# The squares of the RMS norms, moved from GpSimd to ScalarE and VectorE

## What was changed

ScalarE squares the half of `X` right behind its four scalings, for all norms but the first; VectorE adds the squares into `SSUM` right behind its four remainders. GpSimd keeps the first norm's squares alone. The counts on the semaphore `ssum` follow: four a norm instead of two.

```diff
@@ -655,6 +655,10 @@
                                          scale=COLS[:, gain(nu) + f:gain(nu) + f + 1])
                     if b % 2:
                         ins.then_inc(xg_hi, 1)
+                if nu:
+                    if half:
+                        act.wait_ge(ssum, 4 * nu)
+                    act.activation(SQ[:], X[:, 4 * half:4 * half + 4, :], ACT.Square).then_inc(ssum, 1)
 
             def norm_y(nu):
 
@@ -1039,6 +1043,14 @@
                     ins = dve.scalar_tensor_tensor(XGL[:, f, :], X[:, f, :], COLS[:, gain(nu) + f:gain(nu) + f + 1],
                                                    XGH[:, f, :].bitcast(F32), ALU.mult, ALU.subtract)
                 ins.then_inc(xg_lo, 1)
+                if nu:
+                    dve.wait_ge(ssum, 4 * nu - 1 + 2 * half)
+                    link(dve.tensor_tensor(SQ[:, 0:2, :], SQ[:, 0:2, :], SQ[:, 2:4, :], ALU.add))
+                    if half == 0:
+                        dve.tensor_tensor(SSUM[:, 0, :], SQ[:, 0, :], SQ[:, 1, :], ALU.add).then_inc(ssum, 1)
+                    else:
+                        link(dve.tensor_tensor(SQ[:, 0, :], SQ[:, 0, :], SQ[:, 1, :], ALU.add))
+                        dve.tensor_tensor(SSUM[:, 1, :], SSUM[:, 0, :], SQ[:, 0, :], ALU.add).then_inc(ssum, 1)
 
             def newton(out, v, y, t):
 
@@ -1630,7 +1642,7 @@
             for i in range(DEPTH):
                 la = i // 3
                 if i % 3 == 0:
-                    pool.wait_ge(ssum, 4 * i + 2)
+                    pool.wait_ge(ssum, 8 * i + 2)
                     pool.memset(WGP[:], 0.0).then_inc(fill_out, 1)
                     pool.wait_ge(fill_out, FILL[i])
                     pool.wait_ge(gsel_done, la + 1)
@@ -1679,11 +1691,6 @@
                     pool.tensor_tensor(CSS[:, 1, :], CSQ[:, 0, :], CSQ[:, 1, :], ALU.add).then_inc(css_out, 1)
                     pool.wait_ge(css_out, 2)
                     res = ST["co", i]
-                squares(2 * i + 1, 0, res.g0)
-                squares(2 * i + 1, 1, res.g0 + 1, ST["ff1", i].u0 + 6)
-                if i < DEPTH - 1:
-                    squares(2 * i + 2, 0, ST["ff2", i].g0)
-                    squares(2 * i + 2, 1, ST["ff2", i].g0 + 1, ST[("bqkv", "dq", "up")[i % 3], i + 1].u0 + 6)
 
 
         @block.tensor
@@ -1730,7 +1737,7 @@
 
             def stat(nu, evacuated):
 
-                pe.wait_ge(ssum, 2 * nu + 2)
+                pe.wait_ge(ssum, 4 * nu + 2)
                 pe.wait_ge(group_out, evacuated)
                 for c in range(2):
                     ins = mm(PS[:, 6 + c, T:T + T // 2], ONES[:], SSUM[:, 1, c * T // 2:(c + 1) * T // 2])
@@ -1752,7 +1759,7 @@
                 for tb, t0, n in TBS:
                     if tb == 2:
                         ins.then_inc(yo_done, 1)
-                        pe.wait_ge(ssum, 4 * DEPTH + half + 1)
+                        pe.wait_ge(ssum, 8 * DEPTH - 2 + half + 1)
                         for x, c0, m in TBS:
                             ins = mm(PS[0:m, 3, x:x + 1], YQ[:, 4 * half, c0:c0 + m], ONES[:, 0:1],
                                      half == 0 and x == 0, half == 1, skip_group_check=True)
```

## The program it belongs to

```python
def _rmsnorm(x, g):
    xf = x.astype(jnp.float32)
    y = xf * lax.rsqrt(jnp.mean(xf * xf, axis=-1, keepdims=True) + EPS)
    return (y * g.astype(jnp.float32)).astype(x.dtype)
...
    for i in range(DEPTH):
        h = _rmsnorm(x, norm_mix[i])
        # y = mixer i % 3 of h
        x = x + y
        x = x + _sq_relu_mlp(_rmsnorm(x, norm_mlp[i]), w_ff1[i], w_ff2[i])
    return (_rmsnorm(x, norm_final), ...)
```

## Baseline

| | |
|---|---|
| time, median of 3 runs | 1848.71 us (1847.6 to 1855.51) |
| the profiled execution | 1852.62 us, span 1850.8 us, granted TensorE clock 0.992 |
| PE (TensorE) busy | 1801.2 us, 97%, 13571 matmuls |
| DVE (VectorE) busy | 1143.0 us, 62% |
| ACT (ScalarE) busy | 867.6 us, 47% |
| POOL (GpSimd) busy | 169.0 us, 9% |
| chain that ended last | PE 89%, DVE 7%, ACT 3%, issue 1% |

### Profiler output for the unedited kernel

How to read it: one execution, slowest core, us unless ns; L and a number is a source line. 1 busy time by engine, 2 the same in 40 slices (tenths; PEclk the granted TensorE clock), 3 DMA queues, 4 the chain that set the end, 5 groups by cost and what they waited for, 6 DMA issues and landing times.

```text
span 1850.8 us, 34743 instructions
## 1 busy us (share of the span) xinstructions
PE 1801.2 (97%) x13571; PEld 1671.0 (90%) x13571; DVE 1143.0 (62%) x1843; ACT 867.6 (47%) x1463; POOL 169.0 (9%) x116
## 2 busy tenths in 40 slices
PE   7999999999999999999999999999999999999997
PEld 6999855999999989999987799999999865999997
DVE  5886567666556545664576676555887557665543
ACT  4565322455444375554445555544555422455543
POOL 2000122110011001000120020011000023110000
PEclk9999999999999999999999999999999999999998
DMA  4556323555555614555533155555565513555552
GB/s 147 171 164 171 121 92 125 194 150 169 167 164 168 192 61 140 160 159 170 166 108 118 40 155 170 160 169 161 152 160 182 154 58 137 182 154 167 170 163 90
DMA packets 155885, 272.98 MB, mean 147 GB/s; under 512 B 22693, under 2 KB 28274, under 8 KB 155770
## 3 DMA queue, kind: packets, MB, share of 16 engines
q1 hardware_dynamic: 155770, 271.37, 47.4%
HBM read 250.55 MB, written 20.78 MB: 147 GB/s over the span
## 4 chain that ended last, share of the span: by engine, by line
PE 89%; DVE 7%; ACT 3%; issue 1%; POOL 0%; DMA 0%; SPq 0%; ACTq 0%; DVEq 0%; POOLq 0%
PE PS L1692 87%; PE PS L1697 2%; DVE WLO L1020 1%; ACT PB L917 1%; DVE HL L1314 1%; DVE C L1263 0%; DMA XIN<-in_x_sample_dram 0%; DVE TMP L1560 0%; ACT TMP L968 0%; DVE KG L1227 0%; ACT WHI L640 0%; DVE KG L1228 0%; DVE NT L1046 0%; DVE NT L1045 0%; DVE NV L1051 0%
## 5 line engine op out<-in xcount | busy, mean ns | idle before, releaser
L1020 DVE TENSOR_TENSOR WLO<-RAWT,WHI 128x512 fp32r<-128x512 f32 (+1 forms) x904 | 642.4, 728 | 494.5 <-ACT WHI L640 492.5
L640 ACT ACTIVATE WHI<-RAWT 128x512 fp32r<-128x512 f32 (+1 forms) x904 | 553.9, 625 | 648.4 <-PE PS L1692 647.8
L1692 PE MATMUL PS<-XGH,WHI 128*128 128x288 f32 x1776 | 527.7, 297 | 12.8 <-DVE WLO L1020 12.7
L1692 PE MATMUL PS<-HH,WHI 128*128 128x288 f32 (+1 forms) x1792 | 528.0, 295 | 4.0 <-issue 4.0
L1692 PE MATMUL PS<-HH,WLO 128*128 128x288 f32 (+1 forms) x1792 | 528.7, 295 | 0.0
L1692 PE MATMUL PS<-HL,WHI 128*128 128x288 f32 (+1 forms) x1792 | 527.6, 294 | 0.0
L1692 PE MATMUL PS<-XGH,WLO 128*128 128x288 f32 x1776 | 525.1, 296 | 0.0
L1692 PE MATMUL PS<-XGL,WHI 128*128 128x288 f32 x1776 | 524.1, 295 | 0.0
L1692 PEld LDWEIGHTS PS<-XGH,WHI 128*128 128x128 f32 x1776 | 333.9, 188 | 18.5 <-DVE WLO L1020 15.3
L1692 PEld LDWEIGHTS PS<-HH,WHI 128*128 128x128 f32 x1792 | 336.1, 188 | 6.8 <-issue 6.6
L1692 PEld LDWEIGHTS PS<-HH,WLO 128*128 128x128 f32 x1792 | 336.1, 188 | 0.0
(11 more groups left out here) (349 smaller groups left out, 1456.9 us busy)
## 6 DMA issues: line engine op xcount, KB each, us to landing
RAWT<-in_w_ff_dram SPq DMA_DIRECT2D x256, 512.0 KB, 3.7
RAWT<-in_a_w_up_dram SPq DMA_DIRECT2D x64, 512.0 KB, 3.9
RAWT<-in_a_w_down_dram SPq DMA_DIRECT2D x32, 512.0 KB, 3.7
RAWT<-in_b_w_qkv_dram SPq DMA_DIRECT2D x24, 512.0 KB, 3.8
RAWT<-in_a_w_q_dram SPq DMA_DIRECT2D x16, 512.0 KB, 3.6
RAWT<-in_a_w_k_dram SPq DMA_DIRECT2D x16, 512.0 KB, 4.0
RAWT<-in_a_w_v_dram SPq DMA_DIRECT2D x16, 512.0 KB, 3.8
C<-in_state_mlstm_C_dram SPq DMA_DIRECT2D x8, 1024.0 KB, 5.7
```

Source lines behind the costliest of these rows:

```text
L640: act.activation(hi, raw, ACT.Copy).then_inc(weight_hi, 1)
L1020: dve.tensor_tensor(lo, raw, hi, ALU.subtract).then_inc(weight_lo, 1)
L1692: return pe.matmul(out, lhsT, rhs, start=start, stop=stop, **kw)
```

## On the chip

The edit hardly moved the run time (+0.38%).

| | before | after |
|---|---|---|
| time, median of 7 runs each | 1852.08 us | 1857.64 us (1856.83 to 1862.18) |
| ratio after to before | | 1.0038, 95% interval 1.0024 to 1.0052 |
| span of the profiled execution | 1850.8 us | 1855.9 us |

A forecast was written before the change was run, and what follows sets the result against it. The prediction took TensorE, busy for 97% of the span, to bound the kernel. It summed 4 us in second halves, 3 us in first halves and nothing in layer 2's short stage to plus 7 us: 1856 us, range 1850 to 1862.

The forecast's parts named there:

- same: The outcome that the kernel's time stays the same: chance 0.62, against 0.34 for slower and 0.04 for faster.
- Second halves: Hand-over of the second half: fifth weight remainder ends at 378.85, TensorE wants it at 378.2; 0.65 us, six stages, 4 us.
- First halves: Hand-over of the first half: remainder ends at 356.4, seventh unit wanted at about 356.0; 0.45 us, seven times, 3 us.
- Layer 2's short stage: Fifth unit comes about 2 us later and the 1.8 us wait before layer 2's statistics goes: nothing in sum.
- The other side: VectorE, freed of GpSimd's contention, keeps every unit on time; only the 1.8 us wait counts: 1846 us.

## Review

### Why the prediction was right

The main cause of the measured 0.38%: at each hand-over of half the residual to the next stage, two for each norm behind the first, the additions stand on VectorE ahead of the remainder of the next weight, and in the first halves ScalarE's square has already delayed VectorE by about 1 us. TensorE, busy for 97% of the span, waits at thirteen places, 7 x 0.40 + 6 x 0.65 us. With the square alone moved, and the additions left to GpSimd and made late, the ratio was 0.9991 (0.9981 to 1.0001) and all thirteen waits were gone; with VectorE's work alone and no square, the six second halves kept 0.46 us each and the first halves nothing. Put behind the eighth remainder of the group instead, the same additions on VectorE made the kernel not slower at all: ratio 0.9986 (0.9974 to 0.9997).

- **Sum and time.** The prediction said 7 us more, 1856 us, and gave "same" the largest chance, 0.62. Measured: ratio 1.0038, or 7.0 us, with 4.4 to 9.6 as the interval. That the time itself, 1857.64 us, came within 2 us is in part luck: the kernel before took 1852.08 us in this comparison, 3.4 us over the 1848.71 that the prediction started from, and the medians lie only 5.6 us apart.
- **Second halves: 0.65 us in six stages.** Measured 0.65, as 0.71 at the hand-over and 0.06 back soon after. The prediction laid VectorE's operations end to end (remainders of the residual, additions of 0.75, 0.45 and 0.45 us, the fifth weight remainder) and set their end against the time at which TensorE, at 1.6 us a unit, wants the fifth unit. The points on the way held: from the start of the residual's addition it put the additions' end at 6.1 us and the remainder's at 6.7; measured, 6.0 and 6.6. With VectorE's work alone and no square, 0.46 of the 0.65 us stays; the rest is the square's, which ends too late for the first addition to begin at once.
- **First halves: 0.45 us, seven times.** Measured 0.40, which is also what the prediction's own times give (a remainder that ends at 356.4, wanted at 356.0). The size was right and the cause half said. The prediction's words name the additions, and the end of GpSimd's contention as relief. Its time for the end of the residual's remainders, 354.55, lies about 1.05 us later than VectorE's timeline of the kernel before gives once GpSimd is taken away: from 350.43, 1.3 us for two weight remainders and 1.8 for those of the residual end at 353.5. Those 1.05 us are just what ScalarE's square was measured to hold VectorE up by: from the residual's addition to the pair of weight remainders it is 4.81 us with the square and 3.76 without. So the square was counted without being named, or the size is luck; the prediction doesn't say which. Without the square the step is zero. Either the square alone or the additions alone is free in a first half; together they cost 0.40 us.
- **Layer 2's short stage: nothing.** Measured -0.23 us: the wait for GpSimd's sum went, worth 2.06 us between starts, and a wait for the fifth unit that costs 1.83 us more than before came in its place, as predicted. TensorE there in the changed kernel:

```profile
945.09 0.37 PE L1699 MATMUL PS<-XGH,WHI 128*128 128x288 f32 x1 [1.94 <-DVE WLO L1024]
```

- **The other side: VectorE freed of contention, 1846 us.** The contention is real and cost TensorE next to nothing. (The figure is a slip of the sum: 1848.71 less 1.8 is 1846.9.) With no squares at all, so with neither the contention nor the new work, the ratio was 0.9987 (0.9978 to 0.9996), and in the trace layer 2's wait of about 2 us was won and 0.06 us in each of six second halves. VectorE had spent its slowness out of its own idle time. So GpSimd's squares, 84 us of work, were free but for some 2 us, and leaving them out altogether won no more than that.

### What to carry to other kernels

Before work is moved off a slow engine, ask what its slowness costs the engine that bounds the kernel: here about 2 us of 1850. The price of the move is then set by the place in the new engine's order, not by that engine's busy share: 1.2 to 1.7 us of additions cost, behind a square on ScalarE, 0.40 to 0.65 us at each hand-over directly ahead of a weight that TensorE is about to want, and nothing two or four weights later. Where matmuls are pipelined, read lost time from the distance between starts; the list of waits showed nothing in five of the thirteen places and 0.2 us in two more.

### What the runs showed of the hardware

VectorE and GpSimd hold each other up while both work between SBUF tiles. Two remainders of 128x512 took 2.55 us beside GpSimd's square and additions, and 1.29 us without them; over the whole kernel the mean remainder fell from 727 to 695 ns with the squares left out. The kernel before, end of layer 0's mixer:

```profile
350.43 2.55 DVE L1020 TENSOR_TENSOR WLO<-RAWT,WHI 128x512 fp32r<-128x512 f32 x2 [1.81 <-ACT WHI L640]
350.67 1.76 POOL L1620 TENSOR_TENSOR SQ<-SQ 128x576 f32<-128x576 f32 x1
352.51 1.14 POOL L1622 TENSOR_TENSOR SSUM<-SQ 128x288 f32<-128x288 f32 x1
```

The second remainder ends at 352.98, 0.55 us behind GpSimd's first addition, and the next VectorE instruction, the first remainder of the residual (352.90 to 353.96), 0.31 us behind GpSimd's second. It goes so all through that trace: of 56 remainders, of weights or of the residual, that began while GpSimd was at work on squares or their sums, 42 of 512 columns ended 0.55 us behind GpSimd's instruction and 12 of 288 columns 0.31 or 0.32 us, however long that instruction had still to run (one of 128 columns ended 0.14 us behind, and one of 384, begun 0.21 us behind GpSimd, ended inside). GpSimd is held up too: its addition of 576 columns took 1.75 to 1.77 us beside remainders of 512 columns and 1.52 us beside those of 288. The Trainium skill, "SBUF — State Buffer", section "SBUF: two separate sides", says that VectorE's instructions with two SBUF inputs and GpSimd's share a pair of ports as an exclusive lock, so that the later one waits for the other's whole instruction; the trace agrees, but for that one.

VectorE's additions between SBUF tiles were very regular in the changed kernel: 757 ns for 576 columns and 458 ns for 288. The Trainium skill, "VectorE: DVE Perf Modes", section "The TRN2 errata — SBUF-src ops pay a fixed extra latency per instruction", gives (N+151)/0.96 ns for a float32 addition of N columns, an estimate of 757 and 457 ns; the trace agrees.
